# Reordering the work around the fold stage, the output projection and the last norm of an encoder layer

### Which function is being tuned?

```python
xn = rmsnorm(x, g_mix)
z = xn @ w_in
y_a = b_gate * conv3(c_gate * h, w_conv)                  # 384 columns
y_b = einsum(real(fft2(u_f over tokens, head dim)), w_f)  # 256 columns, 4 heads
pooled = mean over windows 2, 4, 8, 16 of u_p - u_p       # 384 columns, 4 groups
y_c = (pooled @ w_p) * pool_scale
x = x + concat(y_a, y_b, y_c) @ w_out
x = x + (silu(xf @ w1) * (xf @ w3)) @ w2                  # xf = rmsnorm(x, g_ffn), d_ff 2816
out = rmsnorm(x, g_final)
```

### What was edited?

ScalarE's two calls of `pool_means` (in rounds 3 and 4) stand ahead of the squares of the fold block two rounds on; two weight splits and the copy of the pooled differences move one round later. ScalarE and VectorE split output blocks 1 and 2 behind the turned blocks, and blocks 3 to 7 behind the turned-back sums. TensorE makes the pooled products ahead of the folded projection, in PSUM banks 4 and 5 instead of 2 and 3. At the end VectorE adds the third half residual ahead of the first row sum and norms the first half ahead of the second row sum; the last half is multiplied by the gain on VectorE, scaled by the root on ScalarE, and stored from ScalarE's queue.

```diff
     def yp_ps(o):
-        return ps[:, 2 + o // 2, (o % 2) * OWN:(o % 2 + 1) * OWN]
+        return ps[:, ZB + o // 2, (o % 2) * OWN:(o % 2 + 1) * OWN]
...
-        for n in range(2):
-            for b in range(2):
-                cols = slice(b * 512, (b + 1) * 512)
-                sp.wait_ge(o_done, 2 * n + b + 1)
-                sp.dma_start(t["out"][n * P:(n + 1) * P, cols], xm[:, n, cols]).then_inc(out_st, 16)
+        for n, b in ((0, 0), (0, 1), (1, 0)):
+            cols = slice(b * 512, (b + 1) * 512)
+            sp.wait_ge(o_done, 2 * n + b + 1)
+            sp.dma_start(t["out"][n * P:(n + 1) * P, cols], xm[:, n, cols]).then_inc(out_st, 16)
...
-            if i + 2 < NF:
-                fold_square(i + 2)
             if i in (3, 4):
                 pool_means(i - 3)
             elif i == 5:
                 wp_split()
+            elif i == 6:
                 wf_split(0)
-            elif i == 6:
+            elif i == 7:
                 act.wait_ge(pr_done, 1)
                 nc.scalar.activation(pr_hi[:, :, :], pr[:, :, :], ACT.Copy).then_inc(prh, 1)
                 wf_split(1)
+            if i + 2 < NF:
+                fold_square(i + 2)
...
-        for i in range(CT):
-            wo_split(i)
+        wo_split(0)
         for side in range(2):
             at_split(side)
+        wo_split(1)
         z_out(10)
+        wo_split(2)
         conv_hi(2)
-        for i in range(CT, KT):
-            wo_split(i)
         for o in range(CT):
             act.wait_ge(p_mm, CT)
             nc.scalar.activation(ys_hi[:, 5 + o, :], yp_ps(o), ACT.Copy, scale=pscale[:, o:o + 1]).then_inc(ysp_h, 1)
         act.wait_ge(ab_done, 2)
         nc.scalar.activation(ab_hi[:, :, :, :], ab[:, :, :, :], ACT.Copy).then_inc(abh, 1)
+        for i in range(CT, KT):
+            wo_split(i)
...
+        act.wait_ge(o_gain, 1)
+        act.wait_ge(ors, 2)
+        nc.scalar.activation(xm[:, 1, 512:D], xm[:, 1, 512:D], ACT.Copy, scale=rs_o[:, 1:2]).then_inc(o_last, 1)
+        act.wait_ge(o_last, 1)
+        act.dma_start(t["out"][P:OWN, 512:D], xm[:, 1, 512:D]).then_inc(out_st, 16)
...
-        for n in range(CT):
-            wo_split(n)
+        wo_split(0)
         for side in range(2):
             at_split(side)
         z_out(10)
+        wo_split(1)
         z_out(11)
+        wo_split(2)
         conv_lo(2)
-        turn_back()
         for o in range(CT):
             dve.wait_ge(ysp_h, max(2, o + 1))
...
+        turn_back()
...
         residual(0, y_mm, y_done)
+        residual(1, y_mm, y_done, (0,))
         row_sum(ss_o, 0, OUT_SQ, osum)
-        residual(1, y_mm, y_done)
+        residual(1, y_mm, y_done, (1,))
+        norm_half(0, 0)
         row_sum(ss_o, 1, OUT_SQ, osum)
-        for n in range(2):
-            norm_halves(n, xm, rs_o, ors, g_fin, o_done)
+        norm_half(0, 1)
+        nc.vector.tensor_tensor(xm[:, 1, 512:D], xm[:, 1, 512:D], g_fin[:, 512:D], ALU.mult).then_inc(o_gain, 1)
+        norm_half(1, 0)
...
         z(11)
+        pe.wait_ge(prl, 1)
+        pe.wait_ge(wpl, 1)
+        for i in (8, 9):
+            pe.wait_ge(*z_freed(i))
+        for o in range(CT):
+            blocks = [n for n, (_, out) in enumerate(POOL_BLOCKS) if out == o]
+            for n in blocks:
+                i = POOL_BLOCKS[n][0]
+                ins = product(yp_ps(o), (wp_hi[:, n, :], wp_lo[:, n, :]), (pr_hi[:, i, :], pr_lo[:, i, :]),
+                              n == blocks[0], n == blocks[-1])
+            ins.then_inc(p_mm, 1)
         pe.wait_ge(wfl, FC)
         pe.wait_ge(atl, 2)
...
-        pe.wait_ge(prl, 1)
-        pe.wait_ge(wpl, 1)
-        for o in range(CT):
...
-            ins.then_inc(p_mm, 1)
-
         conv, pooled, fourier = OUT_ROWS[0:3], OUT_ROWS[3:6], OUT_ROWS[6:8]
         pe.wait_ge(ysc_l, CT)
+        pe.wait_ge(ysp_l, CT)
         pe.wait_ge(wol, CT)
...
-        pe.wait_ge(ysp_l, CT)
         pe.wait_ge(wol, 2 * CT)
```

More of the change, by code:

```diff
@@ L222, in program @@
                                     "h_l", "down"))
-    y_mm, y_done, osum, ors, o_done = (m.sem(f"out_{n}") for n in ("mm", "y", "sum", "rs", "done"))
+    y_mm, y_done, osum, ors, o_done, o_gain, o_last = (m.sem(f"out_{n}") for n in ("mm", "y", "sum", "rs", "done", "gain", "last"))
     block = m.stack.enter_context(nc.Block())
@@ L782, in w2_split, with residual @@
             split_lo(w2_lo[f % 2][:, :], w2_raw[f % 3][:, :], w2_hi[f % 2][:, :]).then_inc(w2l, 1)
-        def residual(n, products, done):
-            for b in range(2):
+        def residual(n, products, done, halves=range(2)):
+            for b in halves:
                 cols = slice(b * 512, (b + 1) * 512)
@@ L898, in _, with norm_half @@
         dve.wait_ge(gfin_ld, 16)
+        def norm_half(n, b):
+            cols = slice(b * 512, (b + 1) * 512)
+            dve.wait_ge(ors, n + 1)
+            norm(xm[:, n, cols], xm[:, n, cols], rs_o[:, n:n + 1], g_fin[:, cols], o_done)
         residual(0, y_mm, y_done)
+        residual(1, y_mm, y_done, (0,))
         row_sum(ss_o, 0, OUT_SQ, osum)
-        residual(1, y_mm, y_done)
+        residual(1, y_mm, y_done, (1,))
+        norm_half(0, 0)
         row_sum(ss_o, 1, OUT_SQ, osum)
-        for n in range(2):
-            norm_halves(n, xm, rs_o, ors, g_fin, o_done)
+        norm_half(0, 1)
+        nc.vector.tensor_tensor(xm[:, 1, 512:D], xm[:, 1, 512:D], g_fin[:, 512:D], ALU.mult).then_inc(o_gain, 1)
+        norm_half(1, 0)
     @block.tensor
```

### What does the profiler show before the change?

How to read it: one execution, slowest core, us unless ns; L and a number is a source line. 1 busy time by engine, 2 the same in 40 slices (tenths; PEclk the granted TensorE clock), 3 DMA queues, 4 the chain that set the end, 5 groups by cost and what they waited for, 6 DMA issues and landing times.

```text
span 321.8 us, 4089 instructions; the slowest of 8 cores (317.3 to 321.8 us)
## 1 busy us (share of the span) xinstructions
PE 301.9 (94%) x1609; PEld 250.9 (78%) x1609; DVE 204.2 (63%) x250; ACT 168.8 (52%) x257; POOL 16.1 (5%) x33
## 2 busy tenths in 40 slices
PE   8689978999999999899999999999999999999990
PEld 4587755766899887898888888888888888888880
DVE  0765556989786966767666666656566555555335
ACT  3667345795748333575644555455445555553231
POOL 1112112210000000000000000000000000000001
PEclk9999999999999999999999999999999999999997
DMA  6999899967844450816755445444544444510003
GB/s 191 265 299 299 254 329 306 326 210 254 281 196 176 207 196 2 303 64 259 269 216 198 195 171 184 175 183 179 180 173 181 180 182 182 205 53 0 0 2 130
DMA packets 15061, 61.58 MB, mean 191 GB/s; under 512 B 2193, under 2 KB 2577, under 8 KB 12226
## 3 DMA queue, kind: packets, MB, share of 16 engines
q1 hardware_dynamic: 15042, 61.32, 54.5%
HBM read 60.27 MB, written 1.05 MB: 191 GB/s over the span
## 4 chain that ended last, share of the span: by engine, by line
PE 75%; DMA 10%; DVE 7%; ACT 3%; issue 2%; POOL 1%; SPq 0%; DVEq 0%; ACTq 0%
PE ps L997 23%; PE ps L999 12%; PE ps L251 11%; PE ps L250 11%; PE ps L252 10%; DMA xfold<-in_x_fold 8%; PE ps L943 3%; PE ps L977 2%; DMA x_ext<-in_x_ext 2%; ACT junk L438 2%; DVE w_lo L246 1%; DVE eo L665 1%; PE ps L985 1%; PE ps L911 1%; DVE x_ext L644 1%
## 5 line engine op out<-in xcount | busy, mean ns | idle before, releaser
L246 DVE TENSOR_TENSOR w_lo<-w_raw,w_hi 128x1024 fp32r<-128x1024 f32 (+1 forms) x56 | 92.0, 1643 | 48.3 <-ACT w_hi L541 29.8
L997 PE MATMUL ps<-xf,w_hi 128*128 128x512 f32 x320 | 113.8, 398 | 0.0
L999 PE MATMUL ps<-xf,w_lo 128*128 128x256 f32 x320 | 89.8, 281 | 0.0
L997 PEld LDWEIGHTS ps<-xf,w_hi 128*128 128x128 f32 x320 | 60.1, 188 | 14.7
L999 PEld LDWEIGHTS ps<-xf,w_lo 128*128 128x128 f32 x320 | 60.4, 189 | 0.8
L627 ACT ACTIVATE g<-ps 128x256 f32<-128x256 f32 x44 | 16.3, 374 | 49.9 <-PE ps L999 48.5
L533 ACT ACTIVATE w_hi<-w_raw 128x2048 fp32r<-128x2048 f32 x22 | 41.9, 1902 | 0.0
L250 PE MATMUL ps<-xT_hi,w_hi 128*128 128x290 f32 (+2 forms) x96 | 31.9, 333 | 3.9 <-DVE w_lo L246 2.3
L250 PE MATMUL ps<-w_hi,h_hi 128*128 128x512 f32 x88 | 34.5, 392 | 0.0
L251 PE MATMUL ps<-w_lo,h_hi 128*128 128x512 f32 x88 | 34.5, 392 | 0.0
L252 PE MATMUL ps<-w_hi,h_lo 128*128 128x512 f32 x88 | 34.3, 389 | 0.0
(11 more groups left out here) (122 smaller groups left out, 378.1 us busy)
## 6 DMA issues: line engine op xcount, KB each, us to landing
w_raw<-in_w SPq DMA_DIRECT2D x22, 1024.0 KB, 6.1
w_raw<-in_w SPq DMA_DIRECT2D x22, 512.0 KB, 4.0
xfold<-in_x_fold SPq DMA_DIRECT2D x8, 1024.0 KB, 14.2
w_raw<-in_wz SPq DMA_DIRECT2D x12, 512.0 KB, 12.5
wo_raw<-in_wo SPq DMA_DIRECT2D x8, 512.0 KB, 9.6
x_ext<-in_x_ext SPq DMA_DIRECT2D x2, 512.0 KB, 5.3
wfour_raw<-in_wfour SPq DMA_DIRECT2D x2, 512.0 KB, 13.8
xm<-in_x_own SPq DMA_DIRECT2D x1, 1024.0 KB, 11.6
```

The lines of the kernel that those rows point to most:

```text
L246: return nc.vector.tensor_tensor(out, whole, hi.bitcast(F32), ALU.subtract)
L997: nc.tensor.matmul(out.rearrange("p n q t -> p (n q t)"), hi[:, k, :], xf[:, k, :, :, :].rearrange("p n q t -> p (n q t)"), start=(k == 0) ...
L999: ins = nc.tensor.matmul(out[:, :, 0, :], lo[:, k, :], xf[:, k, :, 0, :], start=False, stop=(k == KT - 1))
```

### How fast was the old version?

| what | before |
|---|---|
| time, median of 3 runs (lowest, highest) | 324.67 us (322.88, 338.68) |
| the profiled execution: its time, the span of its slowest core (6) | 323.56 us, 321.8 us |
| spans of cores 0, 1, 2, 3 | 321.4, 321.1, 319.6, 317.3 us |
| spans of cores 4, 5, 6, 7 | 319.0, 319.1, 321.8, 318.5 us |
| core 6: TensorE busy, VectorE busy, ScalarE busy | 301.9, 204.2, 168.8 us |
| core 6, 60 to 100 us: TensorE busy, granted clock | 39.21 of 40 us, 1.00 |
| core 0, 80 to 120 us: TensorE busy, granted clock | 37.38 of 40 us, 0.96 |
| core 4, 80 to 120 us: TensorE busy | 38.02 of 40 us |

### Faster or slower?

The kernel now needs 0.86% more time.

| what | before | after |
|---|---|---|
| time, median of 8 runs each | 324.25 us | 326.71 us |
| lowest of them | 322.88 us | 324.10 us |
| ratio after / before, 95% interval | | 1.0086 [1.0049, 1.0122] |
| the profiled execution: its time, the span of its slowest core | 323.56 us, 321.8 us (core 6) | 325.64 us, 323.8 us (core 5) |
| spans of cores 0 to 3 | 321.4, 321.1, 319.6, 317.3 us | 323.0, 321.4, 320.6, 319.1 us |

The kernel became slower by 0.86%, about 2.8 us.

The account below looks back on a forecast made before the run. Loads set the pace from 20 to 60 us, then TensorE, nearly gapless. Terms: 2.0 + 0.4 - 1.2 = +1.2 us (core 6), 2.0 + 0.4 - 2.3 - 1.2 = -1.1 us (core 0); forecast 324.2 us, range 321.0 to 327.5.

Parts of the forecast that it names:

- Fold stage: ScalarE, round 4, core 6: second pooling means ahead of block 6's squares delay the table TensorE waits on; +2.0 us.
- strongest way to the other side: Later squares open 3 to 4 us gaps before TensorE, its clock falls, loads follow late: 332 us; over 2% slower 0.04.
- The part given back: ScalarE's first pooling means, moved forward, fill an idle stretch and return a little; no size given.
- Turned blocks: Two output splits move behind the turned blocks, pooled products fill the rest: -2.3 us on core 0, nothing on core 6.
- Output splits 3 to 7: These splits, now behind the turn back, may cost 0.4 us.
- The end: Behind the last matmul: half residual and first product pulled forward, one scaling on ScalarE, last store starts earlier; -1.2 us.
- The slowest core: It sets the time; cores 6 (+1.2 us) and 0 (-1.1 us) stood within 0.4 us before, so no real change.

### Why was the prediction wrong?

The prediction was 324.2 us, no real change, with a range of 321.0 to 327.5 us. The median of 326.71 us lies within that range, but the change is a clear one: 0.86% slower, with an interval of [0.49%, 1.22%].

The main cause of the measured outcome is one swap in ScalarE's program order. In round 4 the second pooling means, which wait for VectorE's sums, were put ahead of the squares of fold block 6. ScalarE then stood idle for 4.3 us in front of the means, and the squares and the scaling of the next table, for which TensorE waits, came behind. With this swap alone in the kernel before, the time rose by 1.29% [1.00%, 1.59%], about 4.2 us; with the swap alone undone in the changed kernel, the time was 0.77% [0.29%, 1.26%] below that of the kernel before (0.5% with one execution of 326.04 us that this ratio leaves out), and 4 to 5 us below that of the whole change. The stretch that holds the last three transforms shows the same: 24.6 us in the mean of the cores before, 28.7 us after the change, 28.9 us with the swap alone, 25.3 us with the swap alone undone.

Point by point:

- Fold stage, forecast +2.0 us because the squares of a fold block, moved behind the means, delay the table that TensorE waits for before the transform of fold block 5. The mechanism was right: the squares of 2.1 us came behind the means, and TensorE's wait in front of that transform grew from 0.47 to 2.87 us in the mean of the cores, +2.4 us. The step that failed is the size of this term. It counted the wait and left out what follows it: on six of the eight cores the granted clock was near 0.5 (1.2 GHz) around the end of the wait, and the transform took 5.2 to 6.4 us instead of 3.7 us, which is another 1.5 us in the mean of all eight. From the start of round 5 to the first turn the cores lost 4.1 us in the mean, 6.1 us on core 0. With useless matmuls put into the wait the clock stayed at 1.00 and the transform took 3.6 to 3.7 us again. The prediction named the clock only in its strongest way to the other side, at a price of some 8 us; it belonged in the sum, at 1.5 us. This agrees with the Trainium skill, "TensorE: Matmul & The Clock Gate", Part 1, which says that a gate halves TensorE's clock according to how busy the engine has been: the fall came in or behind an idle stretch, and not where filler matmuls stood in it, though not every idle stretch of this length brought one.
- The part given back: the first of the two pooling means, moved forward in round 3, was to fill an idle stretch of ScalarE. The time to round 5 fell by 0.5 us in the mean, and no run separates this from the spread of the loads. In round 4 the swap did the opposite: ScalarE's idle stretch there became 4.3 us long, since the work that would have run in it stood behind the waiting instruction.
- Turned blocks, the transformed sums that TensorE turns and VectorE splits: with two output splits moved behind them, the forecast was -2.3 us on core 0 and nothing on core 6. Right in kind: the wait of 2.31 us is gone, and the stretch fell from 17.8 to 13.2 us on core 0 and stayed at 13.2 us on core 6. On core 0 it fell by 4.6 us, twice the forecast, and here too the clock was left out. Before, the granted clock of core 0 was 1.00 up to the end of the wait and 0.75, 0.50 and 0.89 in the three stretches of 2 us behind it, which is 1.7 us of full speed; with the wait that makes 4.0 of the 4.6 us. TensorE reached this stretch 6 us later after the change, but that is not the cause: with the swap undone core 0 reached it at 83.4 us, where it was 83.6 us before, and still took 13.2 us, at a clock of 1.00.
- Output splits 3 to 7, moved behind the turn back, forecast +0.4 us. Measured 0.32 us of wait, and +0.6 us over the stretch from the output projection to the feed-forward.
- The end, forecast -1.2 us. VectorE ended 1.3 us earlier behind the last matmul, but the span ended only 0.8 us earlier: the time from VectorE's last instruction to the end grew from 2.7 to 3.2 us, and no run tells whether ScalarE's scaling or the store from its queue takes it.
- The slowest core. The sum was made for core 6, late with its loads, and for core 0, and gave +1.2 us and -1.1 us. By these terms core 6 would have ended at 321.8 + 1.2 = 323.0 us, 1.2 us above the slowest core before. "No real change" does not follow from that, and so this step failed as well. In the profile after, core 5 was the slowest, which had no wait at transform 5 before and 3.97 us after. A loss that falls on all cores reaches the slowest whichever it is; a gain that only some cores had, like that of the turned blocks, is worth less to the metric than to those cores.

### What carries over to other kernels?

On an engine that runs in program order, order two ready-soon instructions by when their inputs arrive, not by whose consumer seems closer: a waiting instruction holds up all behind it, here 4.3 us of waiting ahead of 2.1 us of work. Before the change that work ran first, and 0.5 us of waiting for the sums was left behind it. A wait put in front of TensorE costs the wait and the slower matmuls behind it, so price both. And test a change of many moves one move at a time: here one swap cost 4 to 5 us, and the rest, measured without it, came out about 2 us below the kernel before.

### What did the runs show of the hardware?

The same wait in front of the transform of fold block 5 cost different cores different amounts. Core 5 after the change waited 3.97 us, its windows of 62 to 66 us, nearly without a matmul, still show a clock of 1.00, and the two stretches of 2 us behind show 0.62 and 0.53: eight matmuls took 5.40 us. Core 0 waited 3.97 us too, from 60.3 to 64.3 us, and there the clock fell inside the wait; the windows of core 0 (columns: stretch, its length, busy time of PE, PEld, DVE, ACT and POOL with the number of instructions, the granted clock, the DMA share and GB/s):

```profile
62.00:64.00 2.00, 0.00 (x0) 0.00 (x0) 0.00 (x0) 2.00 (x5) 0.08 (x1) 0.67 0.93 326
64.00:66.00 2.00, 1.71 (x2) 0.84 (x3) 0.77 (x1) 2.00 (x5) 1.12 (x2) 0.50 1.00 320
66.00:68.00 2.00, 2.00 (x4) 0.81 (x3) 2.00 (x3) 2.00 (x4) 0.00 (x0) 0.50 0.43 166
```

The same eight matmuls took 6.27 us. The length of a wait alone did not settle it. With only ScalarE's eight rounds changed, core 1 waited 3.61 us and its eight matmuls took 3.70 us at full clock, and so did those of core 3 after the change, behind a wait of 2.25 us. Shorter waits were followed by half the clock: 1.83 us on core 4 with only ScalarE's rounds changed, and 1.89 us on core 4 with the swap undone, and in both the eight matmuls took 5.40 us.
